# One projection of a fused transformer kernel as three matmuls per tile instead of two, its sigmoid moved, and a gate row made on chip

### What is the reference?

```python
sh1, sc1, g1, sh2, sc2, g2 = modulation(c, w_mod[i], b_mod[i])     # silu(c) @ w_mod + b_mod, six rows of 1024
...
attn_x = block_attention(qx, concat([kc, kx]), concat([vc, vx]))   # 8 heads of 128
y_a = attn @ w_attn_out
y_b = conformer_conv(u, dw_w, dw_b, ln_g, ln_b, w_conv_out)
mix = (sigmoid(g_a) * y_a + sigmoid(g_b) * y_b) @ w_out
x = x + g1 * mix
hx2 = modulate(rms_norm(x, norm2_g[i]), sh2, sc2)
x = x + g2 * conv_glu_ffn(hx2, w_up[i], ffn_dw_w[i], ffn_dw_b[i], w_down[i])
```

### Which lines change?

Three things are changed. (1) `attnout` no longer multiplies the high weights by high and low activations side by side in one matmul of 512 columns (and the low weights in one of 256): it uses the common `tiles_stage`, three matmuls of 256 columns per tile and step, which accumulate in one bank. So the copy on ACT and the add on DVE that joined two halves are gone. (2) In the last head ACT casts the chunk `attnout0` where it applied the sigmoid to `g_b`, and applies the sigmoid after the copies of the transposed probabilities; DVE splits `attnout0` in the last head, ahead of `mod_row`, instead of behind `branch_b(1)`. `conv_taps` are regrouped (5 and 5 instead of 3 and 5, with 4 fewer ahead). (3) The row `g2` is broadcast by two matmuls of a diagonal in the middle of `down0` and two copies on ACT, instead of through DRAM.

```diff
--- before.py
+++ after.py
@@ -145,14 +145,6 @@
         BANK += [TP + 3, 0, 1, 2]
         _free = 3
         continue
-    if _name.startswith("attnout"):
-        BANK.append(2 - 2 * (int(_name[7:]) % 2))
-        continue
-    if _name == "g1b":
-        BANK += [TP, TP + 1]
-        continue
-    if _name == "wout":
-        _free = 2
     if _name.startswith("band"):
         BANK.append(int(_name[4:]) % 2)
         continue
@@ -166,7 +158,6 @@
 
 
 UP_ACC = {ACC[_name] + _j for _name in UP_BANKS for _j in range(2, 22)}
-UP_ACC |= {ACC[f"attnout{_j}"] for _j in range(4)}
 
 
 def banks_of(i):
@@ -227,7 +218,7 @@
 _freed("ln_var", "ln_ve", 1)
 _freed("ln_bc", "ln_n", 1)
 for _j in range(4):
-    _freed(f"attnout{_j}", "at_sum", _j + 1)
+    _freed(f"attnout{_j}", "ya_done", _j + 1)
 _freed("g1b", "g1b_done", 1)
 _freed("wout", "res_y", 1)
 _freed("down0", "res_y", 5)
@@ -303,8 +294,8 @@
 ss_ready ri_ready xn_ready bt_act bt_dve xf_act xf_dve bx_hi bx_lo xt_ps shift_dve xhi xlo
 q_ss v_done q_ri q_norm q_rot q_tps q_t
 glu_sig conv_in conv_dve ln_c ln_sq ln_ve ln_r ln_diag ln_n ln_y ln_hi ln_lo
-sc_ready nm_ready p_exp p_rec p_scaled pt_ps pt_done a_hi a_lo g_raw g_sig at_hi at_sum yb_done ya_done mg_full mg_hi mg_lo
-diag g1b_done gate_out gate_in res_y res_x ss_half fin_half2 cv_act cv_dve glu_act g_sum up_sum h_full h_hi h_lo
+sc_ready nm_ready p_exp p_rec p_scaled pt_ps pt_done a_hi a_lo g_raw g_sig yb_done ya_done mg_full mg_hi mg_lo
+diag g1b_done g2b_ps g2b_done res_y res_x ss_half fin_half2 cv_act cv_dve glu_act g_sum up_sum h_full h_hi h_lo
 fin_sq fin_ss fin_ss2 fin_ri fin_g fin_x f_ss f_ri f_y f_x fgain
 qk2 v2 z_ps z_abs z_exp z_ln sp_raw sp_ready sp_hi sp_lo tri_r arg_ready a_raw a_ready stick_o
 b_ps b_z b_exp b_tps b_t band_o mx_ss mx_half mx_ri mx_scaled
@@ -363,8 +354,8 @@
         QT = sb("QT", [P, NH, T], F32, ph1)
         KT = sb("KT", [P, NKV, 2 * T], F32, ph1)
         V = sb("V", [P, 4, NKV * HD], F32, ph1)
-        side = sb("side", [P, KD, 2 * T], F32R, ph1)
-        side_hi, side_lo = side[:, :, 0:T], side[:, :, T:2 * T]
+        side_hi = sb("side_hi", [P, KD, T], F32R, ph1)
+        side_lo = sb("side_lo", [P, KD, T], F32R, ph1)
         G = sb("G", [P, 16, T], F32, ph1)
         conv_x = sb("conv_x", [P, KC, T + 2 * PAD + 2], F32, ph1)
         cvt_hi = sb("cvt_hi", [P, KC, T], F32R, ph1)
@@ -593,11 +584,6 @@
             load_gain("final_g", 2)
             norm(2)
             load_gain("g_ffn1_post_2", 0)
-            pool.wait_ge(s["mod_dot"], 16)
-            pool.dma_start(a["gate2"].rearrange("(k p) -> p k", p=P), mod2[:, 24:32], allow_slow_non_contiguous=True)\
-                .then_inc(s["gate_out"], 16)
-            pool.wait_ge(s["gate_out"], 16)
-            pool.dma_start(bc[:, 1, :], bcast(a["gate2"], D)).then_inc(s["gate_in"], 16)
 
             for t in range(TT):
                 pool.wait_ge(s["fin_sq"], 2 * t + 2)
@@ -1042,30 +1028,15 @@
 
             pe.wait_ge(s["a_lo"], NH)
             for j in range(4):
-                si, i = SPLIT[f"attnout{j}"], ACC[f"attnout{j}"]
-                chunk_ready(si)
-                bank_free(i)
-                w = [r[si % NR][:, :].rearrange("p (k n) -> p k n", k=KD) for r in (whi, wlo)]
-                for k in range(KD):
-                    for o in range(2):
-                        pe.matmul(acc[:, BANK[i] + o, :], w[0][:, k, o * P:(o + 1) * P], side[:, k, :], start=(k == 0),
-                                  stop=False)
-                    for o in range(2):
-                        mm = pe.matmul(acc[:, BANK[i] + o, T:2 * T], w[1][:, k, o * P:(o + 1) * P], side_hi[:, k, :],
-                                       start=False, stop=(k == KD - 1))
-                mm.then_inc(s["acc_ready"], 1)
+                tiles_stage(SPLIT[f"attnout{j}"], ACC[f"attnout{j}"], side_hi, side_lo)
                 if j == 1:
                     pe.wait_ge(s["diag"], 1)
                     for b in range(2):
                         bank_free(ACC["g1b"] + b)
                         pe.matmul(accb(ACC["g1b"] + b), negone, half(XN, 2 + b), start=True, stop=True)\
                             .then_inc(s["acc_ready"], 1)
-            def first_tile_of_up():
-                pe.wait_ge(s["g1b_done"], 2)
-                edge_transposes(2, 0)
-
             token_stage(SPLIT["wout"], ACC["wout"], 4, 2, 2, x_tiles, KD,
-                        lambda c: pe.wait_ge(s["mg_lo"], c + 1), tail=4, hook=first_tile_of_up)
+                        lambda c: pe.wait_ge(s["mg_lo"], c + 1), tail=4, hook=lambda: edge_transposes(2, 0))
 
             def ffn_up(n):
                 si, i = SPLIT[f"up{n}"], ACC[f"up{n}"] + 2
@@ -1115,12 +1086,21 @@
                     pe.wait_ge(s["pw_done"], 4)
                     gate_transposes(0)
                     return
-                pe.wait_ge(s["up_sum"], (n + 1) * (NPAIR - 1))
+                if n == 0:
+                    pe.wait_ge(s["g2b_done"], 2)
+                else:
+                    pe.wait_ge(s["up_sum"], 2 * (NPAIR - 1))
                 edge_transposes(3 + n, 0)
 
             def before_chunk(n, c):
 
                 pe.wait_ge(s["h_lo"], NPAIR * n + c + 1)
+                if n == 0 and c == 6:
+                    pe.wait_ge(s["diag"], 2)
+                    pe.wait_ge(s["up_sum"], NPAIR - 1)
+                    for b in range(2):
+                        pe.matmul(acc[:, 1 + b, :], negone, half(FULL, b), start=True, stop=True)\
+                            .then_inc(s["g2b_ps"], 1)
 
             ffn_up(0)
             ffn_down(0)
@@ -1537,11 +1517,7 @@
                     g_out(0)
                 else:
                     pv_hi(h - 1)
-                if h < 7:
-                    splits_to(SPLIT["g2"] + h + 2)
-                else:
-                    act.wait_ge(s["g_raw"], NH)
-                    act.activation(G[:, 8:16, :], G[:, 8:16, :], ACT.Sigmoid).then_inc(s["g_sig"], 1)
+                splits_to(SPLIT["g2"] + h + 2)
                 for t in range(TT):
                     act.wait_ge(s["pt_ps"], TT * h + t + 1)
                     act.copy(PT[:, :, t * P:(t + 1) * P], tp[:, 2 + t, :].rearrange("p (k n) -> p k n", k=4))\
@@ -1557,6 +1533,9 @@
                     ins.then_inc(s["ln_y"], 1)
                     act.wait_ge(s["ln_y"], 1)
                     act.copy(cvt_hi[:, :, :], QT[:, 0:4, :]).then_inc(s["ln_hi"], 1)
+                if h == 7:
+                    act.wait_ge(s["g_raw"], NH)
+                    act.activation(G[:, 8:16, :], G[:, 8:16, :], ACT.Sigmoid).then_inc(s["g_sig"], 1)
                 if h + 1 < NH:
                     g_out(h + 1)
             act.wait_ge(s["c_in"], 16)
@@ -1566,9 +1545,6 @@
             act.activation(G[:, 0:8, :], G[:, 0:8, :], ACT.Sigmoid).then_inc(s["g_sig"], 1)
             splits_to(SPLIT["attnout0"] + 3)
             for j in range(4):
-                i = ACC[f"attnout{j}"]
-                bank_ready(i)
-                act.copy(FULL[:, 2 * j:2 * j + 2, :], acc[:, BANK[i]:BANK[i] + 2, 0:T]).then_inc(s["at_hi"], 1)
                 splits_to(SPLIT["attnout0"] + 4 + j)
                 act.wait_ge(s["mg_full"], j + 1)
                 act.copy(xhi[:, 2 * j:2 * j + 2, :], FULL[:, 2 * j:2 * j + 2, :]).then_inc(s["mg_hi"], 1)
@@ -1631,6 +1607,10 @@
                 n_split[0] = si + 24
 
             ffn_up(0)
+            splits_to(SPLIT["down0"] + 9)
+            for b in range(2):
+                act.wait_ge(s["g2b_ps"], b + 1)
+                act.copy(bc[:, 1, b * 512:(b + 1) * 512], acc[:, 1 + b, :]).then_inc(s["g2b_done"], 1)
             splits_to(SPLIT["up1"])
 
             def final_square(t, b):
@@ -2098,15 +2078,13 @@
                     dve.wait_ge(s["p_exp"], TT * h + t + 1)
                     dve.reciprocal(prec[:, t:t + 1], psum_[:, t:t + 1]).then_inc(s["p_rec"], 1)
 
-                conv_taps(4)
                 if h:
                     pv_lo(h - 1)
                 if h == 6:
                     bank_ready(ACC["ln_var"])
                     dve.tensor_copy(lnv, accb(ACC["ln_var"])[:, 0:TT]).then_inc(s["ln_ve"], 1)
-                conv_taps(3)
-                if h < 7:
-                    splits_to(SPLIT["g2"] + h + 2)
+                conv_taps(5)
+                splits_to(SPLIT["g2"] + h + 2)
                 conv_taps(5)
                 if h == 5:
                     bank_ready(ACC["ln_mean"])
@@ -2134,7 +2112,6 @@
             mod_row("modB")
             branch_b(0)
             branch_b(1)
-            splits_to(SPLIT["g2"] + 9)
             dve.wait_ge(s["c_sig"], 1)
             dve.tensor_tensor(bc[:, 1, :], bc[:, 1, :], XN[:, 0, :], ALU.mult).then_inc(s["c_row"], 1)
             pv_lo(NH - 1)
@@ -2149,13 +2126,10 @@
             splits_to(SPLIT["attnout0"] + 3)
             for j in range(4):
                 i = ACC[f"attnout{j}"]
-                dve.wait_ge(s["at_hi"], j + 1)
-                at = FULL[:, 2 * j:2 * j + 2, :]
```

(11 more changed lines are left out.)

### What did one profiled run look like?

One profiled execution on the slowest core, in us unless ns is written; L12 is line 12 of the kernel. 1 busy time (PEld: TensorE's weight loads), 2 busy tenths in 40 slices (PEclk: granted clock), 3 DMA queues, 4 the chain that ended last, 5 costly groups with the idle time before them and its releaser, 6 DMA issues.

```text
span 979.3 us, 14504 instructions
## 1 busy us (share of the span) xinstructions
PE 959.9 (98%) x5720; PEld 824.2 (84%) x5720; DVE 690.7 (71%) x895; ACT 484.2 (49%) x644; POOL 56.7 (6%) x92
## 2 busy tenths in 40 slices
PE   7999999999999999999999999999999999999997
PEld 4697788788988888889888888898988988888885
DVE  3689998479879999757777764465555667776454
ACT  3565466664355555324545433258853454443343
POOL 0251000000000000010000000101001000000000
PEclk9999999999999999999999999999999999999999
DMA  9954254466475555943665555183421654555511
GB/s 379 394 212 169 103 218 154 167 248 231 154 298 195 212 193 208 326 174 119 247 245 205 184 207 210 44 306 137 171 87 44 237 215 172 213 212 182 207 44 43
DMA packets 27842, 190.12 MB, mean 194 GB/s; under 512 B 3120, under 2 KB 3376, under 8 KB 5776
## 3 DMA queue, kind: packets, MB, share of 16 engines
q1 hardware_dynamic: 26192, 184.23, 50.8%
q0 software_dynamic: 1456, 5.12, 1.7%
q10 hardware_dynamic: 144, 0.07, 0.0%
HBM read 188.35 MB, written 1.05 MB: 193 GB/s over the span
## 4 chain that ended last, share of the span: by engine, by line
PE 52%; DVE 1%; POOL 0%; ACT 0%; issue 0%; DVEq 0%; POOLq 0%; ACTq 0%
PE acc L1085 15%; PE acc L1088 8%; PE acc L672 6%; PE acc L674 6%; PE acc L673 6%; PE acc L814 3%; PE acc L675 1%; PE acc L677 1%; PE acc L676 1%; PE acc L797 1%; PE acc L1234 0%; DVE X L2326 0%; DVE XN L1838 0%; DVE XN L1843 0%; PE acc L1147 0%
## 5 line engine op out<-in xcount | busy, mean ns | idle before, releaser
L1812 DVE TENSOR_TENSOR wlo<-raw,whi 128x2048 fp32r<-128x2048 f32 x135 | 308.3, 2289 | 145.5 <-ACT whi L1348 145.4
L1348 ACT CAST whi<-raw 128x2048 fp32r<-128x2048 f32 x139 | 263.2, 1906 | 126.1 <-PE acc L674 84.0
L1085 PE MATMUL acc<-x_parts,whi 128*128 128x512 f32 x960 | 301.8, 396 | 0.0
L1088 PEld LDWEIGHTS acc<-x_parts,wlo 128*128 128x128 f32 x960 | 180.3, 188 | 42.6
L1088 PE MATMUL acc<-x_parts,wlo 128*128 128x256 f32 x960 | 188.7, 278 | 0.0
L1085 PEld LDWEIGHTS acc<-x_parts,whi 128*128 128x128 f32 x960 | 146.2, 189 | 0.0
L672 PE MATMUL acc<-whi,h_hi 128*128 128x512 f32 x264 | 103.0, 390 | 0.0
L674 PE MATMUL acc<-whi,h_lo 128*128 128x512 f32 x264 | 102.7, 389 | 0.0
L673 PE MATMUL acc<-wlo,h_hi 128*128 128x512 f32 x264 | 102.7, 389 | 0.0
L675 PE MATMUL acc<-x_parts,whi 128*128 128x256 f32 x288 | 83.2, 289 | 0.0
L677 PE MATMUL acc<-x_parts,wlo 128*128 128x256 f32 x288 | 81.5, 283 | 0.0
(11 more groups left out here) (297 smaller groups left out, 1220.4 us busy)
## 6 DMA issues: line engine op xcount, KB each, us to landing
raw<-in_stream SPq DMA_DIRECT2D x164, 1024.0 KB, 4.8
early<-in_early SPq DMA_DIRECT2D x8, 1024.0 KB, 13.4
X<-in_x SPq DMA_DIRECT2D x2, 512.0 KB, 4.5
G<-in_ctx SPq DMA_DIRECT2D x1, 1024.0 KB, 21.2
bc<-in_g_ffn_post POOLq DMA_DIRECT2D x2, 512.0 KB, 4.5
MX<-in_bias POOLq DMA_DIRECT2D x1, 1024.0 KB, 6.8
out<-X SPq DMA_DIRECT2D x4, 256.0 KB, 2.0
bc<-in_c_row POOLq DMA_DIRECT2D x1, 512.0 KB, 4.0
```

The source lines that it names most:

```text
L1085: pe.matmul(acc[:, BANK[i + q] + o, :], w[0][:, k, o * P:(o + 1) * P], xs[:, k, :], start=(k == 0), stop=False)
L1088: mm = pe.matmul(acc[:, BANK[i + q] + o, T:2 * T], w[1][:, k, o * P:(o + 1) * P], xhi[:, k, :], start=False, stop=(k == KD - 1))
L1348: act.copy(whi[si_slot][:, :], raw[raw_slot][:, :]).then_inc(s["hi_done"], 1)
L1812: dve.tensor_tensor(wlo[slot][:, :], raw[raw_slot][:, :], whi[slot][:, :], ALU.subtract)\
```

### What were the times without the change?

| | before |
|---|---|
| profiled execution, its own time | 981.24 us |
| span of that execution | 979.3 us |
| PE busy / weight loads | 959.9 us (98%) / 824.2 us (84%) |
| DVE busy / ACT busy | 690.7 us (71%) / 484.2 us (49%) |
| granted TensorE clock, mean | 0.999 |
| PE's wait for `wlo` in the attnout stage | 0.9 us, one wait |
| DVE multiplies `convout0` by the sigmoid (`branch_b(0)`, `(1)`, L2132 twice) | 199.57 to 200.86 us |
| first matmul of `convout1` / of `attnout0` / of `wout` | 202.18 / 208.12 / 233.27 us |
| first matmul of `down0`; one of its 11 chunks takes (24 starts, 0.227 apart) | 382.74 us; 5.4 us |
| last of the dot products of `g2` on DVE | ends at 406.01 us |

### What was predicted before the run?

PE, 98% busy, was taken to bound the kernel. Attnout's form, the last head's stall and the g2 broadcast summed to 981.3 + 0.9 + 1.2 + 1.5 = 984.9 us, lowered to 984.6 for small gaps; range 982.7 to 985.8.

### What happened to the run time?

The kernel now needs 0.6% more time.

| | before | after |
|---|---|---|
| median | 981.26 us (980.82 to 981.98, 4 runs) | 986.87 us (986.61 to 988.54, 4 runs) |
| profiled execution / its span | 981.24 / 979.3 us | 986.53 / 984.7 us |
| ratio, after to before | | 1.006, interval 1.0048 to 1.0074 |

The account below looks back on a forecast made before the run.

Parts of the forecast that it names:

- the three-matmul form: In attnout, three 256-column matmuls per tile make a step 0.72 us instead of 0.69: +0.8 to +0.9 us over 32 steps.
- the moved sigmoid and split: In the last head, the later sigmoid frees convout0's bank late and PE stalls about 2.0 us; net +1.1 to +1.3.
- the broadcast: In down0, two more matmuls for g2 hold PE 1.3 us, up to 1.7 with the slower pair behind: +1.5 us.
- the modrow delay: In the last head, the DVE split ahead of mod_row delays the modulation row's turn, but inside the 2.0 us stall.
- the wait that goes: In attnout, PE's 0.9 us wait for a low weight part disappears, since PE comes later than the split.
- The six starts of 0.12 us: In attnout, one step of two tiles is six matmul starts 0.12 us apart, so 0.72 us.
- the slower start behind it: For g1, the same matmul pair holds PE 1.3 us, up to 1.7 with the slower pair behind it.
- nothing else hung on either route: In down0, the diagonal is ready near 408, before chunk 6 near 415, so no wait; the DRAM route was off the path.

### Why was the prediction wrong?

The main cause of the 5.6 us: the change makes PE (TensorE), which is the bound, wait longer for VectorE and ScalarE ahead of the attnout stage (2.0 us in the attention heads and 2.3 us from the last head to attnout), and puts 1.8 us of new matmuls into down0; the attnout stage itself is 0.4 us shorter. The direction was right; the forecast, 984.6 us within 982.7 to 985.8, was too low by 2.3 us.

- **The step that failed: the regrouped convolution taps had no term.** The prediction went through the three-matmul form, the moved sigmoid and split, and the broadcast, and its sum had nothing for the taps, which are now 14 a head instead of 16, with none in VectorE's wait for ScalarE ahead of `pv_lo` (the low part of the attention output). They cost 2.0 us. VectorE stands idle for 1.6 us in each of five heads, the last tap ends at 172.8 instead of 163.7 us, and PE's matmuls for the mean of the layer norm wait 1.8 us for it. With the taps alone put back it took 46.63 us from the scores of head 3 to those of head 7, as before, against 48.63. With 16 taps a head but still none in that gap it took 48.74: PE then waits for the softmax instead. 14 taps with the gap filled were not tried. VectorE is busy for 71% of the span, but before the change for 93.8 of the 100 us from 50 to 150: in the head loop there was hardly room to move work to.
- **The moved sigmoid and the split: 2.0 us of stall forecast, 2.3 measured.** The mechanism was right. The sigmoid's table load (1.28 us) and its work (1.91 us) now come behind the copies of the probabilities, and PE waits 1.3 us for the modulation row (modrow) and then 0.6 us for the bank of `convout1`, together 2.3 us more up to attnout0. That the modrow delay lies inside the same stall was right too: with VectorE's copy of modrow put first, the wait for the bank grew to 2.1 us and the stretch to attnout0 stayed at 24.15 us.
- **The attnout stage: 0 forecast (+0.9 for the form, -0.9 for the wait that goes), -0.4 measured.** The six starts of 0.12 us were right: a step takes 0.72 us, which is 0.8 us more over the stage. The wait went as forecast, and measured from start to start it had cost 1.1 us. One cost stayed unseen: attnout0 moved into the bank that `convout1` leaves. With only the attnout stage changed that exposes a wait of 1.2 us and makes the kernel 0.9 us slower; in the changed kernel it is hidden, since `convout1` itself is late. For the same reason putting the last head's order back alone gave 0.9 us and not 2.3.
- **The broadcast of g2: 1.5 us forecast, 1.8 measured.** The prediction lay between the 1.3 us up to the next start and the 1.7 us with the slower start behind it; it is the full distance that counts. With the route through DRAM put back the kernel took 985.12 us, 1.75 less. That nothing else hung on either route was right.
- **The sum.** The parts as measured one at a time (the taps by their stretch of the trace, the others by medians), 1.75 us for g2, 0.9 for the order of the last head, 0.9 for attnout alone and 2.0 for the taps, add up to 5.6 us, the measured difference. The second and third overlap: behind a late `convout1` the bank costs nothing. By the median the taps put back alone gave 1.2 us and not 2.0; that sum would be 4.8. In that kernel's profiled execution the clock was granted at 1.2 GHz for 3.4 us, and the stretch behind the heads took 0.8 us more.
- **What stays open.** Executions of the changed kernel lie between 986.3 and 988.5 us, those of before between 980.7 and 982.1. In two of three other kernels with the same 1.3 us wait for modrow the clock was granted at 1.2 GHz for 3.4 us behind it, in the changed kernel's profile it wasn't. Such stretches alone don't make up the spread: the mean granted clock was 0.998 both in the execution of 986.32 us and in one of 988.05, and with modrow copied first it was 0.999 in the three executions of 987.9 to 988.1 us and 0.997 in that of 986.66. The cause of the spread stays open.

The Trainium skill, TensorE: Matmul & The Clock Gate, Back-to-back issue gap, gives the isolated gap of two warm matmuls as the columns over 2.4 GHz plus 2.5 ns; worked out from it, 109 ns for 256 columns and 216 for 512 are estimates. The trace, where each matmul has a weight load of its own, has 120 and 227 ns. By the page the three-matmul form would cost 0.2 us over the stage (an estimate: 32 times 655 against 650 ns), by the trace 0.8; the measurement decides.

The Trainium skill, ScalarE: Activation LUTs, What ACT_TABLE_LOAD costs, has 1.28 us for a load and about 1.38 us for a drain with it. The trace agrees with the load (1.28 us at 202.21) and not with the drain: the copy ahead of the load ends at 202.19 and the sigmoid starts at 203.50, with no time left for one.

### What carries over to other kernels?

A filler that stands in an engine's wait for another is worth up to the length of that wait; moved behind the wait it costs the same engine time in each round. Here VectorE's wait was 1.6 us, and with all 16 taps behind it VectorE's round in the head loop took 11.9 instead of 10.6 us. So compare, for each line that a diff moves, what the engine was waiting for at its old place, and count small regroupings as a term. When accumulators are put in other banks, follow who frees each bank in the new order: such a wait may be covered by another today and come out as soon as that one is mended.

### What did the runs show of the hardware?

PE's clock fell to 1.2 GHz behind a wait of only 1.3 us in two profiled executions, and in two others with the same wait it didn't. With the taps put back PE was idle from 199.9 to 201.2 us and then ran matmuls of 8 columns for 0.9 us; the granted clock was 0.50 from 203.2 to 206.6 us, and matmuls of 256 columns started 0.21 instead of 0.12 us apart. The stretch up to attnout0 took 24.99 us, 0.8 more than in the changed kernel's profiled execution, which has the same wait and kept 2.4 GHz. What decides between the two is not shown. Outside the split form, a pair of plain float32 matmuls of 512 columns was recorded as four of 592 ns and held PE for 1.7 us: a broadcast of one row of 1024 this way isn't free beside a route through DRAM that nobody waits for.
